# Fetching two neighbouring weight units with one 2 MB transfer in a decoder step on eight cores

### What is the reference?

```python
def _layer(x, mem_k, mem_v, pool_prev, conv_prev, pos0, ...):
    h = _rms(x, norm_mix)
    proj = h @ w_in                      # 2048 x 4096 -> u | B | C | v
    ya, new_pool = _pool_mixer(pool_prev, u, pos0, w_pool, pool_scale)
    yb, new_conv = _conv_mixer(conv_prev, bg, cg, v, conv_w)
    x = x + jnp.concatenate([ya, yb], axis=-1) @ w_out
    x = x + _cross_attn(_rms(x, norm_attn), mem_k, mem_v, w_q, w_o)
    hm = _rms(x, norm_mlp) @ w_up        # 2048 x 8192
    x = x + jnp.square(jax.nn.relu(hm)) @ w_down
    return x, new_pool, new_conv
```

### What does the change do?

`pair_starts()` chooses the even units `n` for which `n` and `n + 1` are both taken from the shared weights or both from the core's own, each with one source row, and no other load stands before either. There are 113 such pairs. A pair goes with one transfer of 2 MB into two neighbouring buffers, on the semaphore of the first buffer. It is issued when the unit held before by the second buffer has been used. ScalarE waits for that semaphore ahead of both units. All other units, among them the last four, go one by one.

```diff
+SINGLE_TAIL = 4
+
+
+def pair_starts():
+
+    out = set()
+    for n in range(0, SPLITS - SINGLE_TAIL, 2):
+        alike = (n in OWN_ROWS) == (n + 1 in OWN_ROWS)
+        if alike and all(len(OWN_ROWS.get(m, (0,))) == 1 for m in (n, n + 1)) and n not in OTHER_LOADS and n + 1 not in OTHER_LOADS:
+            assert SLOTS[n][0] % 2 == 0 and SLOTS[n + 1][0] == SLOTS[n][0] + 1
+            out.add(n)
+    return out
+
+
+PAIRS = pair_starts()
+
+
+def landings():
+
+    loads, out = {}, []
+    for n in range(SPLITS):
+        slot = SLOTS[n - 1 if n - 1 in PAIRS else n][0]
+        if n - 1 not in PAIRS:
+            loads[slot] = loads.get(slot, 0) + len(OWN_ROWS.get(n, (0,)))
+        out.append((slot, loads[slot]))
+    return out
+
+
+LANDED = landings()
...
+        def raw_pair(n):
+
+            slot = SLOTS[n][0]
+            return RAW[:, slot:slot + 2, :] if slot < RING else MORE_RAW[(slot - RING) // EXTRA][:, :, :]
+
...
-                    slot, _, before = SLOTS[n]
+                    if n - 1 in PAIRS:
+                        continue
+                    slot = SLOTS[n][0]
+                    before = SLOTS[n + 1 if n in PAIRS else n][1]
                     if before is not None:
 
                         sp.wait_ge(units_used, before + 1)
                     elif slot >= RING:
 
                         sp.wait_ge(units_used, EXTRA_FROM[(slot - RING) // EXTRA][1] + 1)
-                    if n in SHARED_SPLITS:
+                    if n in PAIRS:
+                        to = raw_pair(n)
+                        if n in SHARED_SPLITS:
+                            row = SHARED_SPLITS.index(n)
+                            source = weights[row:row + 2]
+                        else:
+                            (first,), (second,) = OWN_ROWS[n], OWN_ROWS[n + 1]
+                            source = own[first:second + 1:second - first]
+                        sp.dma_start(to, source.rearrange("u p n -> p u n")).then_inc(raw_loaded[slot], 16)
+                    elif n in SHARED_SPLITS:
                         sp.dma_start(raw(n), weights[SHARED_SPLITS.index(n)]).then_inc(raw_loaded[slot], 16)
...
-                    slot, count, _ = SLOTS[n]
+                    slot, count = LANDED[n]
                     act.wait_ge(raw_loaded[slot], 16 * count)
```

More of the change, by code:

```diff
@@ L131, in slots @@
 def slots():
-    free, out, held, loads = list(range(RING)), [], {}, {}
+    free, out, held = list(range(RING)), [], {}
     for n in range(SPLITS):
@@ L140, in slots @@
         held.setdefault(slot, []).append(n)
-        loads[slot] = loads.get(slot, 0) + len(OWN_ROWS.get(n, (0,)))
-        out.append((slot, loads[slot], held[slot][-2] if len(held[slot]) > 1 else None))
+        out.append((slot, held[slot][-2] if len(held[slot]) > 1 else None))
     return out
 SLOTS = slots()
+SINGLE_TAIL = 4
[17 more added lines that the diff above has]
+LANDED = landings()
 COPIES = {b: 0 if b == ("mix", 2) else 1 if b[0] == "v" else 2 for b in BLOCKS}
```

### What did one profiled run look like?

How to read it: one execution, slowest core, us unless ns; L and a number is a source line. 1 busy time by engine, 2 the same in 40 slices (tenths; PEclk the granted TensorE clock), 3 DMA queues, 4 the chain that set the end, 5 groups by cost and what they waited for, 6 DMA issues and landing times.

```text
span 847.2 us, 9307 instructions; the slowest of 8 cores (833.6 to 847.2 us)
## 1 busy us (share of the span) xinstructions
PE 762.3 (90%) x3562; PEld 474.1 (56%) x3562; DVE 660.7 (78%) x741; ACT 562.9 (66%) x697; POOL 5.6 (1%) x14
## 2 busy tenths in 40 slices
PE   3859999999996978799979999999999999999994
PEld 2536666687644767675645666555555454554442
DVE  6648898987776967579887988887888677787774
ACT  5465767856766665667766777776777666666662
POOL 0000000000000000000000000000000000000000
PEclk9979999999998989989979999999999999999997
DMA  8999999999999851899999999999999999999982
GB/s 262 328 332 331 334 336 333 329 315 347 319 340 330 260 202 50 257 337 331 341 336 334 332 338 337 335 339 326 342 340 337 335 331 339 341 335 335 331 280 27
DMA packets 42092, 261.91 MB, mean 309 GB/s; under 512 B 6385, under 2 KB 11121, under 8 KB 11328
## 3 DMA queue, kind: packets, MB, share of 16 engines
q1 hardware_dynamic: 41616, 260.48, 92.9%
q0 software_dynamic: 432, 0.84, 0.4%
HBM read 260.08 MB, written 1.22 MB: 308 GB/s over the span
## 4 chain that ended last, share of the span: by engine, by line
DMA 42%; PE 39%; DVE 10%; ACT 7%; issue 2%; SPq 0%; DVEq 0%; ACTq 0%
DMA raw<-weights 37%; PE main L1091 33%; DVE low L737 5%; DMA raw<-own 4%; ACT high L697 4%; PE scores L1212 2%; PE side L1245 1%; ACT main_out L579 1%; DVE folded_sum L759 1%; PE scores L1010 1%; PE side L1111 1%; DVE mem_mixed L876 1%; PE main L1010 1%; ACT mem_mixed L652 1%; PE side L1120 1%
## 5 line engine op out<-in xcount | busy, mean ns | idle before, releaser
L737 DVE TENSOR_TENSOR low<-raw,high 128x1024 fp32r<-128x1024 f32 x384 | 449.7, 1221 | 112.4 <-ACT high L697 111.9
L697 ACT ACTIVATE high<-raw 128x1024 fp32r<-128x1024 f32 x384 | 382.4, 1052 | 145.0 <-DMA raw<-weights 109.8
L1091 PE MATMUL main<-high,tokens 128*68 128x512 f32 x896 | 246.2, 397 | 4.9 <-issue 3.1
L1091 PEld LDWEIGHTS main<-high,tokens 128*68 128x68 f32 x896 | 122.1, 139 | 87.5 <-ACT high L697 6.2
L1091 PE MATMUL main<-high,hidden 128*68 128x512 f32 x512 | 140.4, 396 | 4.9 <-ACT high L697 4.0
L737 DVE TENSOR_TENSOR more_low<-more_raw,high 128x1024 fp32r<-128x1024 f32 x96 | 112.7, 1221 | 22.0 <-ACT high L697 21.9
L697 ACT ACTIVATE high<-more_raw 128x1024 fp32r<-128x1024 f32 x96 | 96.2, 1052 | 38.3 <-DMA more_raw<-weights 33.6
L1091 PE MATMUL main<-low,tokens 128*68 128x512 f32 x344 | 108.7, 397 | 2.9 <-DVE low L737 1.9
L1091 PEld LDWEIGHTS main<-high,hidden 128*68 128x68 f32 x512 | 68.0, 138 | 59.6 <-ACT high L697 14.0
L1091 PEld LDWEIGHTS main<-low,tokens 128*68 128x68 f32 x344 | 45.8, 138 | 40.5 <-DVE low L737 13.5
L1091 PE MATMUL main<-low,hidden 128*68 128x512 f32 x168 | 54.1, 403 | 2.4
(11 more groups left out here) (152 smaller groups left out, 586.4 us busy)
## 6 DMA issues: line engine op xcount, KB each, us to landing
raw<-weights SPq DMA_DIRECT2D x134, 1024.0 KB, 29.8
raw<-own SPq DMA_DIRECT2D x54, 1024.0 KB, 20.2
more_raw<-weights SPq DMA_DIRECT2D x42, 1024.0 KB, 32.3
more_raw<-own SPq DMA_DIRECT2D x6, 1024.0 KB, 25.5
raw<-own SPq DMA_DIRECT2D x8, 512.0 KB, 10.8
mem_rows<-mem SPq DMA_DIRECT2D x1, 2048.0 KB, 32.3
cached_keys<-cache_k SPq DMA_DIRECT2D x1, 2048.0 KB, 27.4
cached_values<-cache_v SPq DMA_DIRECT2D x1, 2048.0 KB, 10.0
```

The source lines that it names most:

```text
L697: act.activation(high_of(n)[:, cols], raw(n)[:, cols], ACT.Copy).then_inc(high_ready, 1)
L737: return dve.tensor_tensor(ins_out, whole, high.bitcast(F32), ALU.subtract)
L1091: ins = pe.matmul(main_bank(b, c)[0:rows, 0:cols], tokens, w[:, kk, cols * c:cols * c + cols], start=start and x == 0, stop=stop and x == ...
```

### How fast was the old version?

| | us |
|---|---|
| median of 3 runs | 852.2 |
| the three runs | 869.3, 852.2, 850.55 |
| profiled execution, its own time | 849.01 |
| span of its slowest core (of 833.6 to 847.2) | 847.2 |
| PE / DVE / ACT busy in the span | 762.3 / 660.7 / 562.9 |

### Faster or slower?

Run time went up by 1.1%.

The kernel with the change is 1.06% slower: the ratio to the kernel before is 1.0106, with a 95% interval of 1.0077 to 1.0135. Medians over 20 runs of each are 864.32 and 852.02 us. They count disturbed executions too, in which one die runs slower than the other; the ratio leaves those out. On 852 us, 1.06% is about 9 us.

The account below looks back on a forecast made before the run. The prediction took the weight stream to bound the kernel, with TensorE close behind. From 852.2 us it took 3 us saved and added 2 us at the restart, giving 851; it forecast 850 us, range 842 to 861.

Parts of the forecast that it names:

- What bounds the kernel: Whole kernel: bound by the weight stream, DMA busy 1.00 from 360 to 800 us at 336 GB/s, TensorE close behind.
- What is saved: Weight stream: 113 fewer issues and completion signals, some 1,800 tiny packets, save 3 to 7 us or nothing; counted 3 us.
- A pair held longer still leaves the queue full, so nothing is lost there: MLP, twelve buffers turning in about 37.4 us: a pair held some 4 us longer leaves the queue full, no loss.
- also enough: Eight-buffer part: the buffers turn in 25 us against a landing of 20.2 us, so the queue suffices there too.
- the 3.1 us of the late start: Every pair: the first unit can be cut only when the second has landed, about 3.1 us later.
- The start hides behind a full ring: Start of the kernel: the wait for the first pair is hidden by a full ring of buffers, no cost counted.
- The restart, some 2 us: Restart after 300 to 360 us, where engines idle (DMA share 0.50): later release of pair buffers costs some 2 us.
- the later release of buffers: A buffer pair is reloaded only when both units are used; counts only at the restart, some 2 us.
- The way named for the other side: Coarse arrivals idle TensorE about 0.2 us per pair and drain the queue at stage changes: 874 us; slower by over 2%: 0.09.
- the 12 us: MLP part of the case for a slower kernel: coarse arrivals lose 12 us there, beside 10 in the eight-buffer half.

Follow-up runs that it names:

- late issue alone: Kernel before, 1 MB transfers, but a pair's two issued back to back only when both buffers are free, each unit cut when itself landed: 1.0004 (0.998 to 1.0029).
- both waits: Kernel before, single 1 MB transfers, pair issued when both buffers are free and first unit cut only when both have landed: 1.0073 (1.0032 to 1.0115).

### Why was the prediction wrong?

The kernel became 1.06% slower, about 9 us, where 2 us less was forecast. The main cause is that two units now arrive as one, and it has two parts of about equal size.

- **The first unit can't be worked on before the second has landed: 3.5 us.** With the units still fetched by single 1 MB transfers, issued as before, and only ScalarE's start of the first held back to the second's landing, the kernel took 1.0075 of the time before (1.002 to 1.013). This ratio can hold some loss of clock besides, since 68% of this kernel's cores were granted under 0.95 of it, and 32% of those before. On cores that were granted 0.96 of it or more, the mean span grew from 833.7 to 837.2 us. With the late issue added to that, the ratio was 1.0073 (1.0032 to 1.0115) and the span 837.1 us; with the late issue alone 1.0004 (0.998 to 1.0029) and 834.6 us.
- **The 2 MB transfers themselves: some 4 us.** The whole change had 841.5 us by the same measure, on a chip on which the kernel before had 833.7 us as well. In all four traces with 2 MB transfers from 40 to 180 us, the rate there is 1.2 to 1.9% under that with 1 MB ones (323.9 against 330.1 GB/s in the change), and both waits without them do not lower it (334.1 against 334.4). Over 40 to 260 us the change's rate is 2.0% lower, which is 4.3 us. That these 4 us come from the 2 MB transfer rests on a difference across two chips and on the rates; why it is slower there is not shown.

The steps of the prediction:

- **What bounds the kernel.** That the weight stream bounds it from 360 us to the end was right: the DMA share after is 1.00 from 360 to 800 us. From 80 to 240 us TensorE hardly pauses either (in the kernel before its waits there, on the slowest core, are 1.2 and 0.3 us, both for VectorE's low parts). There are two bounds close to each other, and only a ring of eight buffers between them. The forecast used the first for the whole kernel.
- **What is saved: 3 us for 113 issues and completion signals.** This step failed. The packets did fall by 1,809, but no row prices one, and no row or ratio shows anything saved: with pairs in the MLP alone, 62 of the 113, the kernel took 1.001 (0.9981 to 1.0038), where the forecast had 62/113 of 3 us, 0.2% faster, at the very edge of that interval. The rate there was 338.5 GB/s beside 338.8 with single transfers. The Trainium skill ("DMA: Bandwidth & Descriptors", in the section "Anatomy of one DMA — SWDGE (gpsimd) path", under "Where the ~2 µs actually goes") says of transfers issued by GpSimd that the write of the semaphore itself is essentially free. The traces agree, in that no saving is seen with transfers that the sync engine issues. The Trainium skill ("SBUF — State Buffer", the section "The DMA setup-cost knee") also advises the largest single transfer that one can form for loads bound by transfers, because of a fixed cost of about 2 us each. Here the stream ran at 337 GB/s in 1 MB units with some ten queued, and 2 MB units did not raise it; for a queue that is never empty the measurement decides.
- **"A pair held longer still leaves the queue full, so nothing is lost there", and eight buffers are "also enough".** This is the step that failed most. The queue did stay full: the DMA share from 40 to 260 us was 1.00 on the mean. But that does not make the 3.1 us of the late start free. Between units 19 and 28, near 90 to 115 us, where TensorE has hardly a pause, VectorE now has to wait for each pair (1.2 to 1.4 us a time on core 1), and the times at which it ends the low parts of the units fell from 0.5 to 4.8 us behind the kernel before. With single transfers and both waits they fell behind by 3.6 us there, against the late issue alone. With the change in the 23 pairs of the mixing and output projections alone the kernel took 1.0067 (1.0041 to 1.0093), the largest part of the loss for a fifth of the pairs. For the MLP's twelve buffers the step held by the ratio (1.001).
- **"The start hides behind a full ring."** This held. TensorE's first product came at 18.40 us instead of 15.07 us (core 1 of each), but by unit 9, near 54 us, only 0.6 us of the delay was left.
- **The restart, some 2 us.** The size was right. The stream restarts behind the transfer of the cached values, and over it, from unit 84 to unit 92, the lag of the low parts grew from 5.6 to 7.3 us in the change, and by 1.7 us with both waits and single transfers. The reason named, the later release of buffers, was for the most part not: the late issue alone, beside the kernel with pairs in the MLP alone, lost 0.5 us there (0.9 to 1.4 us).
- **The way named for the other side.** It had coarse arrivals drain the queue in the eight-buffer half, for 10 us, and cost 12 us in the MLP. That the eight-buffer half loses most, by coarse arrivals, is what happened; the draining is not (the DMA share stayed near 1.00), nor are the 12 us.

Open are why the early rate is lower with 2 MB transfers, and why the lag of 3 to 4 us that arises between units 19 and 28 is kept: with a pair only at the two units around the convolution TensorE waited 2.3 to 4.0 us there and the low parts were 4.5 us behind at unit 47, but by unit 84 they had caught up and the kernel took 1.0001 (0.997 to 1.0032).

### What carries over to other kernels?

Joining two transfers of a stream holds the first half back until the second has landed, and this is paid where the consumer is nearly as busy as the stream and the ring is short; here it cost 3.5 us, mostly with eight buffers. The larger transfer can be slower besides, and the DMA share does not tell. Before pairing, separate its parts: make the consumer wait for both, or the queue wait for both, with the old transfers, since either edit is a few lines. A queue of the right mean depth says little; follow one landmark or the end of each unit through the kernel, and see where the lag arises and whether it is made up. And when runs differ in how much of the clock their cores were granted, compare cores of like clock before reading a ratio of under 1%.

### What did the runs show of the hardware?

A stream of 1 MB transfers with about ten in the queue was already at the rate of 2 MB ones: 338.8 and 338.5 GB/s from 450 to 800 us on one chip. With eight buffers, from 40 to 180 us, 2 MB ones were slower in all four traces that had them: 330.0 against 334.6 GB/s on one chip. Chips differ about as much as the change did: the kernel before took 843.3, 842.8 and 850.3 us in three batches. And a DMA share of 1.00 hid rates from 324 to 335 GB/s from 40 to 180 us, so the share alone does not tell that a stream goes at its full rate.
